# A two-layer hybrid decoder step on one core: the sample attention's matmuls taken in pairs of column groups, the first group's convolutions placed inside it, and the low halves of the scan groups' weights made by accumulating DMAs

## The edit

- Sample attention: `sample_scores` and `sample_values` are called twice instead of four times, for two pairs of sequences at once. Their matmuls alternate between the two pairs, that is between two groups of 32 output partitions. They stand at quarters 0, 7 (scores), 11 (turn), 14, 20 (values) and 22 (out). The scores go to `px01` instead of an `acc` buffer. A call waits for all four slots of `cring`.
- Group 0: the convolutions don't wait for `att_done` or `kv_st` any more. Each follows the evacuation of its tile; the softmax of the sample attention stands between the first and second one on DVE and ACT. POOL's order is written anew around it, with the loads of the cache.
- Memory: `post`, `st`, `acb`, `ea`, `seg` lie over q, k and v; `pre`, `th`, `zs` and others over `rraw`, `rtmp` and `mask`, which lies ahead of `vtok` now. `cout` is gone, the store reads `raw`.
- Padding: ACT writes the sample tokens' padded copy straight from PSUM, one more small ACTIVATE a tile, and POOL copies the saved states of all four tiles at once (`pad_states`), a group ahead.
- Weights of units 27 to 67 of a layer (`ADDED`, 41 of 170): ACT writes `wlo` = -`whi`, and POOL issues a DMA that reads the unit from HBM once more and adds it onto `wlo` in SBUF. PE waits for that DMA (`w_added`) besides `w_split`. POOL's subtraction for these units is gone, and with it its waits for single steps of the scan.
- DVE: `decay_states` comes after `conv(3)` instead of before it.

The diff, cut to its core:

```diff
+ADDED = range(U_GRP + 6 + AHEAD, U_MRG + 2)
-SAMPLE_K_AT = (0, 1, 2, 3)
-SAMPLE_TURN_AT = 7
-SAMPLE_V_AT = (9, 10, 13, 14)
-SAMPLE_OUT_AT = 16
+SAMPLE_K_AT = (0, 7)
+SAMPLE_TURN_AT = 11
+SAMPLE_V_AT = (14, 20)
+SAMPLE_OUT_AT = 22
...
                 for j, (slot, use, *added) in enumerate(units):
                     pe.wait_ge(w_split[slot], use + 1)
+                    if added:
+                        pe.wait_ge(w_added[slot], added[0])
...
+                def sample_scores(half):
+                    if half == 0:
+                        pe.wait_ge(pt_done, 16 * L + 17)
                         pe.wait_ge(qzs_ready, L + 1)
+                    for k in range(4):
+                        pe.wait_ge(c_loaded[k], 64 * L + 16 * half + 16)
+                    pair = (2 * half, 2 * half + 1)
+                    terms = [(k, p) for k in range(2) for p in range(2)]
                     for g, lo, n in ((1, 0, SEQ), (0, SEQ, P), (2, SEQ + P, P)):
+                        for t, (k, p) in enumerate(terms):
+                            for bb in pair:
+                                b = 2 * bb + k
+                                mm = nc.tensor.matmul(px01[32 * bb:32 * bb + 32, lo:lo + n], qzs[:, g, p, b, :],
+                                                      cring[:, b % 4, p * KEYS + lo:p * KEYS + lo + n],
+                                                      start=t == 0, stop=t == 3)
+                                if g == 2 and t == 3:
+                                    mm.then_inc(c_used, 1)
...
-                nc.scalar.activation(whi[:, slot, :], whole[:, slot, :], ACT.Copy).then_inc(w_hi[slot], 1)
+                hi = nc.scalar.activation(whi[:, slot, :], whole[:, slot, :], ACT.Copy)
+                if u in ADDED:
+                    act.drain()
+                    hi = nc.scalar.activation(wlo[:, slot, :], whi[:, slot, :].bitcast(F32), ACT.Copy, scale=-1.0)
+                hi.then_inc(w_hi[slot], 1)
...
                     if s is None:
-                        tile(0)
-                        act.wait_ge(ss_max, L + 1)
-                        nc.scalar.activation(sc_s, sc_s, ACT.Exp, bias=rowmax[:, 0:1], accum_out=rowsum[:, 0, 0:1])
-                        act.drain().then_inc(ss_exp, 1)
-                        tile(1)
-                        tile(2)
-                        tile(3)
                         act.wait_ge(par_half, L + 1)
-                        act.wait_ge(kv_st, 16 * L + 16)
-                        act.wait_ge(att_done, L + 1)
                         for q in range(4):
+                            tile(q)
                             conv_init(q)
                             conv_act(q)
+                            if q == 0:
+                                act.wait_ge(ss_max, L + 1)
+                                nc.scalar.activation(sc_s, sc_s, ACT.Exp, ...)
+                                act.drain().then_inc(ss_exp, 1)
...
                         for q in range(4):
                             conv(q)
                             silu(q)
+                            if q == 0:
+                                sample_softmax()
+                            elif q == 1:
+                                sample_turned()
+                        sample_output()
...
-            def low_half(L, u, h):
...
+            def low_added(L, u):
                 slot, use = unit(L, u)
+                pool.wait_ge(w_hi[slot], use + 1)
+                pool.dma_start(wlo[:, slot, :], row(A["wst"], L * UNITS + u, "u p n -> (u p) n").bitcast(F32R),
+                               accum_op=ALU.add).then_inc(w_added[slot], 16)
+                pool.sem_inc(w_split[slot], 1)
...
                     if not scans:
+                        hold(pool, acc_done, COUNTED * L + N_ATT + 4 * RES)
                         pool.memset(raw[:, :, 0:PAD], 0.0)
+                        pad_states(g)
+                        load_cache("kc", range(4, 8), 1)
+                        low(L, u + AHEAD)
+                        load_cache("vc", range(0, 4), 3)
+                        low(L, u + 1 + AHEAD)
+                        hold(pool, acc_done, COUNTED * L + N_SMP + 1)
+                        hold(pool, kv_st, 16 * L + 16)
                         load_decay(g, L * GROUPS + g)
                         load_state(g, L * GROUPS + g)
+                        low(L, u + 2 + AHEAD)
+                        load_cache("vc", range(4, 8), 5)
+                        store_tail(g)
                         low(L, u + 3 + AHEAD)
...
                     if late:
                         hold(pool, st_st, 16 * s)
                         load_state(gs, s)
                     if projects:
+                        pad_states(g)
                     last = U_GRP + 6 * gs + 5 + AHEAD
+                    if last in ADDED:
+                        low_added(L, last)
+                    elif not projects:
+                        low(L, last)
                     if projects:
+                        low_added(L, u + AHEAD)
+                        low_added(L, u + 1 + AHEAD)
                     hold(pool, h_ready, 4 * s + 4)
```

More of the change, by code:

```diff
@@ L100, in unit, with unit_of @@
     return u % SLOTS, L * SLOT_USES[u % SLOTS] + u // SLOTS + rounds
+def unit_of(L, u):
+    slot, use = unit(L, u)
+    same = [v for v in ADDED if v % SLOTS == slot]
+    return (slot, use, 16 * (L * len(same) + same.index(u) + 1)) if u in ADDED else (slot, use)
 def build(nc, A):
@@ L220, in build @@
         zs = reg.take(2, T)
-        acb = reg.take(HG, T)
-        ea = reg.take(HG, T)
-        seg = reg.take(2, HG, P)
         mdec = reg.take(HG, P)
@@ L289, in build @@
         w_split = [sem(f"w_split{i}") for i in range(SLOTS)]
+        w_added = [sem(f"w_added{i}") for i in range(SLOTS)]
         w_used = [sem(f"w_used{i}") for i in range(SLOTS)]
@@ L652, in sample_scores @@
+                    for g in range(3):
+                        for t, (k, p) in enumerate(terms):
+                            for bb in pair:
+                                mm = nc.tensor.matmul(
+                                    px01[32 * bb:32 * bb + 32, KEYS + g * TS:KEYS + (g + 1) * TS],
+                                    qzs[:, g, p, 2 * bb + k, :], qkvT[:, 6 + 2 * g + p, SEQ:T],
+                                    start=t == 0, stop=t == 3)
+                    if half == 1:
                         mm.then_inc(acc_done, 1)
@@ new lines, in sample_turned @@
+                def sample_turned():
+                    dve.wait_ge(spt_t, L + 1)
+                    for half in range(2):
+                        out = ptz[:, half].rearrange("p k (q e n) -> p k q e n", q=4, e=2)[:, :, :, half, :]
+                        src = px01[:, 0:KEYS].rearrange("p (k q e n) -> p k q e n", k=6, q=4, e=2)[:, :, :, half, :]
+                        nc.vector.tensor_copy(out, src)
+                    nc.vector.tensor_copy(ptn, X[2][0:TS, 0:3 * P].rearrange("p (g n) -> p g n", g=3))
+                    dve.drain().then_inc(spt_done, 1)
```

204 lines of the change are left out of this document (84 added, 120 removed).

## The program it belongs to

```python
D_MODEL, SEQ, DEPTH, DEC_BATCH, DEC_SEQ, PAST_LEN = 1024, 512, 2, 8, 4, 512

def decoder_layer(x, ...):                    # run for the prompt (512 tokens) and for 8 x 4 sample tokens
    proj = einsum('bld,de->ble', x, w_in)     # z, xBC, dt, q, k, v, gates
    y_ssm, conv_new, h_new = ssd_mixer(z, xbc, dt_raw, conv_buf, h0, ...)   # conv width 4, SiLU, chunked scan
    o_attn, kv_rows = dilated_mixture_attention(q, k, v, pos, kv_bufs)      # three window/dilation groups
    merged = gate_ssm * (y_ssm @ w_ssm_br) + gate_attn * (o_attn @ w_attn_br)
    x = layer_norm(ALPHA * x + merged @ w_o, ln1_g, ln1_b)
    hid = square(relu(x @ w_up))
    return layer_norm(ALPHA * x + hid @ w_down, ln2_g, ln2_b), kv_rows, conv_new, h_new
```

## Baseline

| | |
|---|---|
| median of 3 runs | 2818.69 us (2814.87 to 2821.53) |
| the profiled execution's own time | 2816.02 us |
| its span, first to last instruction | 2814.3 us |
| mean granted clock of TensorE | 0.971 |
| PE busy | 2623.7 us (93%) |
| DVE, ACT, POOL busy | 1240.3, 1056.6, 1066.7 us |
| moved by DMA | 278.65 MB, 99 GB/s on average |

### Its profile

One profiled execution on the slowest core, in us unless ns is written; L12 is line 12 of the kernel. 1 busy time (PEld: TensorE's weight loads), 2 busy tenths in 40 slices (PEclk: granted clock), 3 DMA queues, 4 the chain that ended last, 5 costly groups with the idle time before them and its releaser, 6 DMA issues.

```text
span 2814.3 us, 52103 instructions
## 1 busy us (share of the span) xinstructions
PE 2623.7 (93%) x21394; PEld 2466.6 (88%) x21408; DVE 1240.3 (44%) x1907; ACT 1056.6 (38%) x1540; POOL 1066.7 (38%) x825
## 2 busy tenths in 40 slices
PE   7989899999799989999999897999997999999997
PEld 7966788888699989999999567888887999899997
DVE  4350677787611442021344407778875115310213
ACT  3251456555422253132242405555553222531322
POOL 4311344444333344343353013444443333543441
PEclk9999999999899999999999998999998999999999
DMA  4224233333222222222222242333331222222221
GB/s 142 82 103 157 82 116 128 121 120 117 86 90 81 84 75 83 89 89 84 83 91 78 106 150 97 124 124 120 110 139 66 79 87 85 75 83 89 87 85 70
DMA packets 66796, 278.65 MB, mean 99 GB/s; under 512 B 8272, under 2 KB 8336, under 8 KB 60224
## 3 DMA queue, kind: packets, MB, share of 16 engines
q1 hardware_dynamic: 51264, 182.74, 19.0%
q0 software_dynamic: 15360, 93.47, 9.1%
HBM read 247.10 MB, written 29.07 MB: 98 GB/s over the span
## 4 chain that ended last, share of the span: by engine, by line
PE 82%; DVE 8%; ACT 4%; POOLq 2%; DVEq 1%; issue 1%; DMA 1%; POOL 1%; ACTq 0%; SPq 0%
PE acc L412 22%; PE acc L413 21%; PE acc L415 21%; DVE region L1440 3%; POOLq L1791 2%; PE px L677 2%; PE acc L642 2%; PE px L735 1%; PE acc L457 1%; PE px L747 1%; DVE region L1558 1%; DVE region L1552 1%; PE acc L835 1%; PE px L604 1%; PE px L711 1%
## 5 line engine op out<-in xcount | busy, mean ns | idle before, releaser
L412 PE MATMUL acc<-xhi,whi 128*128 128x272 f32 x3552 | 994.8, 298 | 5.6 <-ACT region L892 3.3
L1693 POOL TENSOR_TENSOR wring_parts<-wring,whi 128x1024 fp32r<-128x1024 f32 x254 | 620.1, 2443 | 945.4 <-ACT whi L885 930.6
L413 PE MATMUL acc<-xlo,whi 128*128 128x272 f32 x3552 | 963.3, 290 | 0.0
L415 PE MATMUL acc<-xhi,wring_parts 128*128 128x272 f32 x3552 | 739.3, 289 | 0.0
L412 PEld LDWEIGHTS acc<-xhi,whi 128*128 128x128 f32 x3552 | 674.2, 190 | 28.1 <-issue 20.5
L413 PEld LDWEIGHTS acc<-xlo,whi 128*128 128x128 f32 x3552 | 673.9, 190 | 3.0
L885 ACT ACTIVATE whi<-wring 128x1024 fp32r<-128x1024 f32 x340 | 358.8, 1056 | 831.2 <-DMA wring<-in_wst 723.0
L415 PEld LDWEIGHTS acc<-xhi,wring_parts 128*128 128x128 f32 x3552 | 558.8, 189 | 0.0
L412 PE MATMUL acc<-region_parts,whi 128*128 128x272 f32 x1792 | 488.7, 290 | 15.1 <-DVE big_parts L1616 8.0
L413 PE MATMUL acc<-big_parts,whi 128*128 128x272 f32 x1536 | 419.4, 291 | 0.0
L415 PE MATMUL acc<-region_parts,wring_parts 128*128 128x272 f32 x1792 | 371.4, 289 | 0.0
(11 more groups left out here) (236 smaller groups left out, 2872.0 us busy)
## 6 DMA issues: line engine op xcount, KB each, us to landing
wring<-in_wst SPq DMA_DIRECT2D x340, 512.0 KB, 3.3
region<-scratch_ac POOLq DMA_DIRECT2D x16, 1088.0 KB, 6.7
region<-in_st POOLq DMA_DIRECT2D x16, 1024.0 KB, 5.2
out_stout<-region POOLq DMA_DIRECT2D x16, 1024.0 KB, 4.8
big<-in_kc POOLq DMA_DIRECT2D x16, 768.0 KB, 5.9
big<-in_vc POOLq DMA_DIRECT2D x16, 768.0 KB, 5.6
out_kv<-region POOLq DMA_DIRECT2D x2, 3264.0 KB, 10.8
region<-in_x SPq DMA_DIRECT2D x8, 272.0 KB, 5.0
```

The source lines that it names most:

```text
L412: nc.tensor.matmul(o, w_hi_, hi, start=first, stop=False)
L413: nc.tensor.matmul(o, w_hi_, lo, start=False, stop=False)
L415: mm = nc.tensor.matmul(out[:, 512 * h:512 * h + HT], w_lo_, parts(h)[0], start=False, stop=last)
L1693: pool.tensor_tensor(wlo[:, slot, :], whole[:, slot, :], whi[:, slot, :].bitcast(F32), ALU.subtract)\
```

## Expected

PE's own work was taken to bound group 0, plus a 10.9 us convolution wait; later groups lost 29.6 us a layer to waits and clock. Terms 31 + 25 + 0.5 a layer, 113 in all, gave 2706 us, range 2675 to 2762.

## Timing with the edit

Faster: a run takes 4.0% less time than it did.

The changed kernel takes 2706.7 us (median of four runs, 2704.8 to 2710.7) against 2820.1 us for the kernel before on the same chip: a ratio of 0.960, with a 95% interval of 0.959 to 0.962. The forecast was 2706, range 2675 to 2762. The profiled execution of the changed kernel took 2710.7 us, span 2709.0; that of before had a span of 2814.3.

A forecast was written before the change was run, and what follows sets the result against it.

The forecast's parts named there:

- Pairs: Sample attention's matmuls: alternating two column groups costs 0.54 of before, saving 23 us a layer (19.5 to 25.5).
- issues of 35 ns: Short sample-score matmuls (L648): bound by 24 issues at 35 ns, so gaining perhaps nothing or half; 1.0 us taken.
- First stage: Group 0 with the sample attention, to the first scan step: 70 us instead of 101, 31 a layer (23 to 36).
- Groups: Groups 1 to 7 of a layer: of 29.6 us lost, 25 go (15 to 29.6).
- What POOL held up goes: Groups: ACT's 32.8 us wait in six groups for POOL's padding, with PE's square queued behind it, disappears.
- DVE is not what PE waits longest for: Groups: POOL's port contention slows DVE's taps, but DVE is not PE's longest wait; no separate size given.
- the wait at L711: Turn opening a scan: PE's 1.0 us wait for DVE's `add_states` goes.
- Late additions: Rival, chance 0.17: unit u+2's DMA lands late or ACT's pass delays the square; only group 0 gains, 2757 us.
- some 8 us into the group: POOL issues unit u+2's accumulating DMA then; PE wants it at about 21, so 13 us allowed, 6 used.
- the additions as the bound: Rival, chance 0.10: six additions a group in one queue set PE's pace; slower, 2835 us at 10.1 us each.
- Last scan: Each layer's last scan: state store and two POOL subtractions stay; 0.5 us gained (-2 to 3).
- Sum: Whole kernel: 31 + 25 + 0.5 = 56.5 us a layer, 113 in all.

## Looking back

### Why the prediction was right, and where it was not

The number was right to within 1 us, and part of that is luck: the traces give 8 us less gain than the sum, and the medians stand just these 8 us further apart than the traces. And the main reason given for the groups was false.

**Pairs.** The mechanism was right and the factor a little off: 0.50 instead of 0.54. L666 gains in full, 48 instructions in 0.93 us or 19 ns each, so L648 was not bound by issues of 35 ns. PE's own work fell by 25.4 us a layer (23 forecast, 19.5 to 25.5). The 2.38-fold gain that the Trainium skill (TensorE: Matmul & The Clock Gate, Measured speedup vs the span model) gives for three groups, scaled to two, makes an estimate of 1.6; the trace has 2.0 against two separate calls, and 1.8 for L698 against the same call with the pairs undone (9.71 to 5.38 us). Of the 25.4 us about 6 come from joining calls, which the prediction had no term for.

**First stage.** 32.1 and 31.7 us against 31. The waits were 3.4 and 3.8 us for 3, at the places named, and on top the matmuls at a lower clock behind one of them, 1.7 us, which I had not counted; the larger gain of the pairs (2.4 us) paid for them.

**Groups.** 20.4 and 22.6 us against 25 (15 to 29.6). The step that failed is "What POOL held up goes": I read the 32.8 us of ACT's wait for the padding as what delays the square. The runs show that this wait can be taken away for the most part without a gain (12.0 us left in the kernel before with its decay load later, 6.7 with the padding on ACT and the subtraction in halves), or be left at 23.3 us without a loss to the square (the changed kernel). And the sentence "DVE is not what PE waits longest for" took the last releaser for the cause. In the kernel before the padding did come last; but behind it lay DVE's work, stretched by the subtraction, and once the padding was gone this held the square instead: by the gate in one run, by the taps in the other. The row was before me: taps of up to 2835 ns against 845. With the scan's steps as fences the subtraction cost 25.9 us a layer (390.9 to 365.0), without them 52.8 (417.8 to 365.0). On the other side I let the wait at L711 go entirely, and 0.34 us of each stayed. A piece of some 3.5 us a layer belonged to the first stage's term: the clock behind the long wait. The part on `decay_states` held: 4.8 us by the run with the old order.

**Late additions.** As a rival this had 13 us of room against 6. The step that failed is "some 8 us into the group": in the fourth group POOL waits 8.1 us for the state store to land, then comes the state load, and then the drain, which I had not counted, 7.7. The DMA went out 17.7 us into the group. Unit u+2 and no other was late, as the rival said, but by 0.7 to 1.6 us in five of fourteen groups, 5.9 us in all. The landing (6.7 for 6) and the DMA share (0.70 to 0.72 for 0.67) were sized well, so the additions as the bound were far off.

**Last scan.** 62.0 against 61.9 us: nothing instead of 0.5.

**Sum.** By the traces 105.3 us instead of 113: 7 less in the groups and 1 in the last scans, 2 more in the first stages, and some 1.5 outside the three terms. That the median came out at 2706.7 all the same comes from the 8 us by which the two profiled executions stand off their medians, not from the working; the traces don't show which stage the other executions had them in.

### What to carry to other kernels

An engine's last releaser is not the cause of its wait: follow the chain one step further, and where a DVE instruction on it is longer than its own minimum in the trace, look at what POOL does at that moment; here POOL's subtraction cost PE 26 to 53 us a layer without being named in one of PE's waits in the groups. If you give POOL's work to DMAs that POOL issues, take every POOL drain out from behind them, or put it ahead of a wait that must be made anyway. And count more for a long wait of PE than its length: here the group behind a wait of 16.0 us took 55.0 us instead of 51.5, at a granted clock of 0.95.

### What the runs showed of the hardware

- POOL's drain waits for the landing of a DMA that POOL issued ahead of it: 5.9 to 7.8 us of standstill, each within 0.25 us of the load's time to landing, and up to 8.8 us of ACT's wait in the kernel before with additions.
- Two groups of 32 output columns side by side, for 128x512 and 128x256 operands: 5.38 us for 48 instructions, as long as 24 on one group took before. In one call with one group after the other, 48 took 9.71 us (L698).
- DVE instructions with two SBUF inputs beside POOL's subtraction took 1676 ns instead of 691 and 3.54 us instead of 1.29; the subtraction itself took 1654 ns a half on average. Beside accumulating DMAs in the place of the subtraction the taps kept 842 and 844 ns (the changed kernel, and the kernel before with additions).
- An accumulating DMA of 512 KB from HBM into SBUF landed after 6.7 us and took POOL 0.9 us to issue, against 3.3 us to landing for the plain load of the same size on SP's queue. With 36 of them in six groups, a state store landed after 7.5 us instead of 4.8, a state load after 6.9 instead of 5.2, and SP's plain load of a unit after 4.4 instead of 3.4. For the bytes written they kept the DMA engines busy twice as long as the queue's transfers before: 178 GB/s against 365.
- A wait of PE of 0.92 us was followed by 8 us at a mean granted clock of 0.79, and matmuls of 5.4 us took 7.06; the same wait in layer 2 (0.93 us) was followed by a clock of 1.00 and 5.38 us. A wait of 10.9 us was followed by 3.6 us at 0.50.
